# Prompt attention: the scores of two neighbouring key segments placed side by side, ahead of the first one's transposes

## The chip, the core and the metric

The kernel runs on one core of one Trainium2 chip. The metric is device time in microseconds (us) of one launch, median of several runs. Engines are named as in the profile: PE is TensorE's matmul, PEld its weight load, DVE is VectorE, ACT is ScalarE, POOL is GpSimd, SP the engine that issues most DMAs.

## What is computed

One inference step of a one-layer encoder: 2048 prompt tokens and 8 streams of 16 new tokens pass through a combined input projection, differential attention (4 heads), a gated linear recurrence (4 heads), an output projection and a mixture of experts. The change touches the prompt's attention alone. There, a block of 128 queries sees all keys up to its own 64-token chunk, with two score maps to a head, whose softmaxes are subtracted:

```python
def diff_attention(q, k, v, q_pos, k_pos, lam):
    s = jnp.einsum('bqhcd,bkhcd->bhcqk', q, k) * (A_HEAD_DIM ** -0.5)   # c: two maps, d = 64
    visible = (k_pos[None, :] // CHUNK) <= (q_pos[:, None] // CHUNK)
    p = jax.nn.softmax(jnp.where(visible, s, -jnp.inf), axis=-1)
    w = p[:, :, 0] - lam * p[:, :, 1]
    return jnp.einsum('bhqk,bkhe->bqhe', w, v)
```

## The kernel before

Four parts run one after the other: `project` (input projection and recurrence), `attend_sample`, `attend_mix` and `experts`. The change lies in `attend_mix`, which takes the time from about 1121 to 1840 us of the profile.

`attend_mix` walks over 64 units, one for each of 16 query tiles and 4 heads (`UNITS`). A unit's keys are cut into segments of four blocks of 128 keys (`seg_of`): tiles 0 to 3 have one segment, 4 to 7 two, 8 to 11 three, 12 to 15 four, and the last segment is one to four blocks wide. So there are 160 segments. Each goes through this chain:

- `scores` (PE, L1660): two matmuls, one for each map, on 64 rows of the array each, into one of two PSUM tiles `sps` that are used by turns. It first waits until the exponentials of the segment before the last have read that tile (`e_ok`).
- `seg_max` (DVE, L1404), then `expo` (ACT, L1317): one exponential for each map.
- after a unit's last segment `factor` (ACT, L1324) and `factors` (DVE, L1414 to L1417), then `weigh_second` (POOL, L1262) and `weigh` (DVE, L1422) for each segment.
- `turn` (PE, L1669): one transpose for each key block into the single PSUM tile `tps`, and `copy_T` (ACT, L1333) out of it.
- `weighted` (PE, L1679): one matmul for each key block, summed into one PSUM tile `ops`; `out_row` (ACT, L1307) copies it away.

`turn` and `weighted` run two units behind `scores` (`LAG = 2`). In each unit PE also does half of an output projection (`mixing`: L1697, four matmuls of 512 columns), in a tile's fourth unit the router's logits (L1717), and in a tile's first unit two small matmuls (L1727, L1728) that wait for the routing which DVE works out at the end of the unit before (`route`, to L1498).

Every engine's order is written out by hand, unit by unit, and each engine takes its own list strictly in order. ACT's list for a unit with four segments is: `out_row`; `copy_T` of segment 0; then `expo` 0, `copy_T` 1, `expo` 1, `copy_T` 2, `expo` 2, `copy_T` 3, `expo` 3; then `factor` and, in some units, row statistics. DVE's is `factors` of the unit before, `seg_max` 0, `seg_max` 1, `weigh` 0 of the unit before, and so on by turns. The change leaves both as they are.

Of the kernel before, what the change touches and what calls it, by code (L numbers as in the profile page):

```python
# [86 lines left out]
def wait(eng, sem, value):  # L87

    if not isinstance(value, int) or value > 0:
        eng.wait_ge(sem, value)  # L90
# [918 lines left out]
def attend_mix(nc, dr, consts, keep, pre):  # L1009
# [19 lines left out]
    def count(u):  # L1029
        return len(SEGS[u]) if 0 <= u < NU else 0  # L1030
# [5 lines left out]
    def head(u):  # L1036
        h = UNITS[u][1]
        return slice(h * P, (h + 1) * P)
# [4 lines left out]
    with ExitStack() as ctx:  # L1043
# [604 lines left out]
        def _(pe):  # L1648
            def scores(u, s):
                p, hd = UNITS[u]  # L1650
                n = FIRST[u] + s
                k0, kw = SEGS[u][s]
                if hd == 0 and s == 0:
                    pe.wait_ge(q_in[p % 2], 16 * (p // 2) + 16)
                if hd == 0 and s == 0 and p in GROUPS:
                    pe.wait_ge(t_in[GROUPS.index(p)], 32)
                wait(pe, e_ok, n - 1)
                for c in range(2):
                    r = slice(64 * c, 64 * c + 64)
                    mm = pe.matmul(sps[n % 2][:, c, 0:kw * P], q[r, p % 2, head(u)], k[r, k0:k0 + kw, head(u)], start=True, stop=True)  # L1660
                mm.then_inc(s_ps, 1)

            def turn(u, s):
                n = FIRST[u] + s
                k0, kw = SEGS[u][s]
                pe.wait_ge(w_ok, n + 1)
                wait(pe, wt_sb, n)
                for b in range(kw):
                    mm = pe.transpose(tps[:, b * P:(b + 1) * P], p0[:, u % 3, (k0 + b) * P:(k0 + b + 1) * P], ident[:, :])  # L1669
                mm.then_inc(tg_ps, 1)  # L1670

            def weighted(u, s):
                n = FIRST[u] + s
                k0, kw = SEGS[u][s]
                if s == 0:
                    wait(pe, o_ok, u)
                pe.wait_ge(wt_sb, n + 1)
                for b in range(kw):
                    mm = pe.matmul(ops[:, 0:P], wT[:, n % 2, b * P:(b + 1) * P], v[:, k0 + b, head(u)],  # L1679
                                   start=(s == 0 and b == 0), stop=(s == count(u) - 1 and b == kw - 1))  # L1680
                mm.then_inc(pv, 1)
# [48 lines left out]
            def mixing(it, step):  # L1730
                if step < 2 and there(it - 2):
                    project_out(it - 2, 1, step)
                if step >= 2 and there(it - 1):
                    project_out(it - 1, 0, step - 2)
                if step == 3 and there(it - 3):
                    logits(it - 3)
                if step == 0 and there(it - 4):
                    ranks(it - 4)

            for u in range(4 * ROUNDS):  # L1740
                it, step = divmod(u, 4)
                cur, old = count(u), count(u - LAG)
                for s in range(max(cur, old)):
                    if s < old:
                        turn(u - LAG, s)
                    if s < cur:
                        scores(u, s)
                    if s == 0:
                        mixing(it, step)
                    if 0 < s < old:  # L1750
                        weighted(u - LAG, s - 1)
                if not max(cur, old):
                    mixing(it, step)
                if old:
                    weighted(u - LAG, old - 1)
# [511 lines left out]
```

## Time and profile before

| | |
|---|---|
| median of 3 runs | 2802.02 us (2799.67 to 2804.51) |
| the profiled execution's span | 2802.3 us |
| PE busy | 2671.6 us (95% of the span) |
| DVE, ACT, POOL busy | 1528.7, 763.7, 715.8 us |
| units of one, two, three, four segments | 1121.5 to 1198.8, to 1341.4, to 1522.7, to 1746.2 us |

A busy PE in the profile is the time in which some matmul is in flight; the idle time before an instruction is listed with the instruction on another engine that ended it. Each f32 matmul stands in the profile as two records, so a segment's scores are four records and a unit's half projection is eight.

### The profile page before, as it was taken

Reading aid. Unit: us, or ns where it says so; the run is one execution under the profiler, and the core shown is the slowest. Engines: PE = TensorE matmul, PEld = TensorE weight load, DVE = VectorE, ACT = ScalarE, POOL = GpSimd, SP = SyncE. Lnnn points to the kernel's source line nnn. Section 1 sums busy time; section 2 is a strip of 40 time slices with the busy share of each in tenths; the row PEclk is TensorE's granted clock in tenths of the full one; section 3 lists DMA queues with packets and bytes.
Section 4 is the critical chain, followed back from the end, with each engine's and each line's share of the span. In section 5 each row is a group of like instructions: output and inputs, shape, how many; then the busy total and the mean of one; then the engine's idle time right before and its main releaser. Section 6 shows DMA issues by size and latency. Waiting matters only on the chain. (4 is left out here: it accounts for less than half of the span.)

```text
span 2802.3 us, 38824 instructions
## 1 busy us (share of the span) xinstructions
PE 2671.6 (95%) x11801; PEld 1600.5 (57%) x11802; DVE 1528.7 (55%) x2880; ACT 763.7 (27%) x2102; POOL 715.8 (26%) x1000
## 2 busy tenths in 40 slices
PE   8999999999999987899999999879999999999996
PEld 6767777767777767455555555534444444444442
DVE  3455555555555555577677767644444444544443
ACT  1212222222222221555556566201111111111111
POOL 2111111111111120121222221243443434434332
PEclk9999999999999998899999999889999999999998
DMA  7000000100000018322212111579998878898883
GB/s 256 31 31 34 26 26 26 39 32 34 26 26 26 30 58 299 113 96 91 79 58 76 61 46 47 168 278 386 389 388 300 323 250 325 326 338 325 295 287 131
DMA packets 234249, 432.73 MB, mean 154 GB/s; under 512 B 32226, under 2 KB 89954, under 8 KB 234160
## 3 DMA queue, kind: packets, MB, share of 16 engines
q1 hardware_dynamic: 168688, 324.48, 32.4%
q0 software_dynamic: 30768, 94.78, 9.2%
q10 hardware_dynamic: 34704, 12.37, 1.8%
q8 instruction: 46, 0.75, 0.1%
q14 instruction: 43, 0.35, 0.0%
HBM read 324.78 MB, written 94.95 MB: 150 GB/s over the span
## 5 line engine op out<-in xcount | busy, mean ns | idle before, releaser
L686 PE MATMUL z_psum<-w_in_sb,hT 128*128 128x512 f32 x1088 | 484.6, 596 | 0.0
L680 PE MATMUL z_psum<-hT,w_in_sb 128*128 128x128 f32 x3264 | 375.4, 276 | 3.1 <-DMA w_in_sb<-in_w_in 3.1
L680 PEld LDWEIGHTS z_psum<-hT,w_in_sb 128*128 128x128 f32 x3264 | 370.4, 193 | 4.0 <-issue 4.0
L2126 PE MATMUL gate_psum<-w_in_sb,block_rows_T 128*128 x720 | 321.9, 601 | 15.4 <-DVE block_rows_T L2032 9.5
L686 PEld LDWEIGHTS z_psum<-w_in_sb,hT 128*128 128x128 f32 x1088 | 200.4, 190 | 222.0 <-issue 220.9
L2140 PE MATMUL down_psum<-w_down_sb,hidden_T 128*128 x720 | 316.3, 592 | 1.1 <-DVE hidden_T L2048 1.1
L2130 PE MATMUL up_psum<-w_in_sb,block_rows_T 128*128 x720 | 316.3, 592 | 0.0
L314 POOL TENSOR_TENSOR level_decay<-log_decay 128x256 f32<-128x256 f32 x116 | 77.1, 665 | 691.6 <-DVE level_operand L509 691.6
L1993 ACT ACTIVATE square_out<-block_out 128x1024 f32<-128x1024 f32 x45 | 46.2, 1027 | 756.2 <-issue 741.0
L1317 ACT ACTIVATE w_in_sb<-score_psum,neg_max 128x512 f32<-128x512 f32 (+3 forms) x320 | 196.9, 622 | 201.9 <-DVE neg_max L1404 201.6
L2126 PEld LDWEIGHTS gate_psum<-w_in_sb,block_rows_T 128*128 128x128 f32 x720 | 138.6, 193 | 191.5 <-issue 191.5
L1697 PE MATMUL y_psum<-w_out_sb,mix_T 128*128 128x512 f32 x512 | 237.6, 608 | 0.9 <-DVE mix_T L1443 0.5
L1262 POOL TENSOR_SCALAR w_in_sb<-w_in_sb,seg_factor,map_coef 128x512 f32<-128x512 f32 (+3 forms) x160 | 112.2, 711 | 490.8 <-DVE seg_factor L1417 490.7
L2140 PEld LDWEIGHTS down_psum<-w_down_sb,hidden_T 128*128 128x128 f32 x720 | 136.7, 190 | 173.7 <-issue 173.7
L2130 PEld LDWEIGHTS up_psum<-w_in_sb,block_rows_T 128*128 128x128 f32 x720 | 136.8, 190 | 172.2 <-issue 172.2
L1404 DVE TENSOR_REDUCE neg_max<-score_psum 128x2 f32<-128x1024 f32 (+3 forms) x160 | 170.1, 1063 | 88.8 <-PE score_psum L1660 86.1
L1884 POOL DMA_INDIRECT w_in_sb<-scratch_h,block_tokens x180 | 172.3, 957 | 81.2 <-issue 40.5
L1679 PEld LDWEIGHTS att_out_psum<-w_in_sb,weights_T 128*128 128x128 f32 x1088 | 133.5, 192 | 76.5 <-issue 60.9
L1697 PEld LDWEIGHTS y_psum<-w_out_sb,mix_T 128*128 128x128 f32 x512 | 92.8, 191 | 137.7 <-issue 131.3
L2037 DVE TENSOR_SCALAR silu_gate<-silu_gate 128x512 f32<-128x512 f32 x45 | 19.4, 432 | 276.5 <-ACT silu_gate L1980 276.5
L1679 PE MATMUL att_out_psum<-w_in_sb,weights_T 128*128 128x128 f32 x1088 | 157.2, 288 | 9.4 <-ACT weights_T L1333 9.1
L1660 PE MATMUL score_psum<-w_in_sb,att_q 64*128 64x512 f32 (+3 forms) x640 | 162.1, 584 | 2.3 <-PEq L72 1.5
(319 smaller groups left out, 3318.0 us busy)
## 6 DMA issues: line engine op xcount, KB each, us to landing
w_in_sb<-in_w_e_gate SPq DMA_DIRECT2D x32, 2048.0 KB, 13.3
w_in_sb<-in_w_e_up SPq DMA_DIRECT2D x32, 2048.0 KB
w_down_sb<-in_w_e_down SPq DMA_DIRECT2D x32, 2048.0 KB
w_in_sb<-in_w_in SPq DMA_DIRECT2D x7, 2048.0 KB, 20.6
hidden_by_lane<-hidden ACTq DMA_DIRECT2D x720, 16.0 KB
scratch_z<-z_ring SPq DMA_DIRECT2D x34, 256.0 KB, 2.0
scratch_y<-w_in_sb SPq DMA_DIRECT2D x17, 512.0 KB, 2.6
scratch_h<-h SPq DMA_DIRECT2D x17, 512.0 KB, 2.6
```

What stands on the lines that cost most here:

```text
L680: mm = pe.matmul(out[:, hd * P:(hd + 1) * P], w[:, g, c, hd * P:(hd + 1) * P], hT[:, u, c, :], start=(c == 0), stop=(c == DC - 1))
L686: mm = pe.matmul(out[:, :], hT[:, u, c, :], w[:, g, c, :], start=(c == 0), stop=(c == DC - 1))
L1262: pool.tensor_scalar(w1, w1, fac[:, u % 2, 1, s:s + 1], coef[:, 1:2], ALU.mult, ALU.mult).then_inc(w1_ok, 1)
L1317: ins = nc.scalar.activation(pr, sps[n % 2][:, c, 0:kw * P], ACT.Exp, bias=nmax[:, u % 2, c, s:s + 1], accum_out=zsum[:, u % 2, c, s:s + 1])
L1404: red(nmax[:, u % 2, :, s:s + 1], sps[n % 2][:, :, 0:kw * P], AX.X, ALU.max, negate=True).then_inc(m_ok, 1)
L1660: mm = pe.matmul(sps[n % 2][:, c, 0:kw * P], q[r, p % 2, head(u)], k[r, k0:k0 + kw, head(u)], start=True, stop=True)
L1679: mm = pe.matmul(ops[:, 0:P], wT[:, n % 2, b * P:(b + 1) * P], v[:, k0 + b, head(u)], start=(s == 0 and b == 0), stop=(s == count(u) - 1 a ...
L1697: mm = pe.matmul(bank(m, part)[:, :], mT[:, m % 2, c, :], wo[:, c, part * HW:(part + 1) * HW], start=(c == 0), stop=(c == DC - 1))
L1884: pool.indirect_dma_start(out=xg[:, u, i, :], out_offset=None, in_=dr["h2"].rearrange("t (j d) -> (t j) d", j=LANES), in_offset=bass.Indir ...
L2126: mm = pe.matmul(gps[:, :], xT[:, u, c, :], part(wg, slot, c), start=(c == 0), stop=(c == DC - 1))
L2130: mm = pe.matmul(ups[:, :], xT[:, u, c, :], part(wu, slot, c), start=(c == 0), stop=(c == DC - 1))
L2140: mm = pe.matmul(dps[:, u, half, :], aT[:, u, c, :], part(wd, slot, c, slice(half * HW, (half + 1) * HW)), start=(c == 0), stop=(c == FC - 1))
```

## The change

The loop on PE over a unit's segments no longer puts a segment's scores behind the transposes of the same number. At an even segment it first issues the scores of that segment and of the next one, if there is one, and then goes on with transposes, projection and weighted sums as before. No instruction is added or taken away, and no other engine's list changes.

```diff
                 for s in range(max(cur, old)):
+                    if s % 2 == 0:
+                        for both_s in range(s, min(s + 2, cur)):
+                            scores(u, both_s)
                     if s < old:
                         turn(u - LAG, s)
-                    if s < cur:
-                        scores(u, s)
                     if s == 0:
                         mixing(it, step)
                     if 0 < s < old:
                         weighted(u - LAG, s - 1)
```

PE in a unit with four segments (the third head of the last tile), before. `score_psum0` and `score_psum1` are the two PSUM tiles of the scores, `weights_T_psum` takes the transposes, `att_out_psum` the weighted sums, `y_psum` the projection:

```order
L1669 MATMUL weights_T_psum<-ident,w_in_sb 128x128 x4
L1660 MATMUL score_psum0<-w_in_sb,att_q 128x512 x2
L1697 MATMUL y_psum<-w_out_sb,mix_T 128x512 x4
L1669 MATMUL weights_T_psum<-ident,w_in_sb 128x128 x4
L1660 MATMUL score_psum1<-w_in_sb,att_q 128x512 x2
L1679 MATMUL att_out_psum<-w_in_sb,weights_T 128x128 x4
L1669 MATMUL weights_T_psum<-ident,w_in_sb 128x128 x4
L1660 MATMUL score_psum0<-w_in_sb,att_q 128x512 x2
L1679 MATMUL att_out_psum<-w_in_sb,weights_T 128x128 x4
L1669 MATMUL weights_T_psum<-ident,w_in_sb 128x128 x4
L1660 MATMUL score_psum1<-w_in_sb,att_q 128x512 x2
L1679 MATMUL att_out_psum<-w_in_sb,weights_T 128x128 x8
```

Every group of scores stands between transposes and something else; the last row holds the weighted sums of two segments.

PE in the same unit, with the change:

```order
L1660 MATMUL score_psum0<-w_in_sb,att_q 128x512 x2
L1660 MATMUL score_psum1<-w_in_sb,att_q 128x512 x2
L1669 MATMUL weights_T_psum<-ident,w_in_sb 128x128 x4
L1697 MATMUL y_psum<-w_out_sb,mix_T 128x512 x4
L1669 MATMUL weights_T_psum<-ident,w_in_sb 128x128 x4
L1679 MATMUL att_out_psum<-w_in_sb,weights_T 128x128 x4
L1660 MATMUL score_psum0<-w_in_sb,att_q 128x512 x2
L1660 MATMUL score_psum1<-w_in_sb,att_q 128x512 x2
L1669 MATMUL weights_T_psum<-ident,w_in_sb 128x128 x4
L1679 MATMUL att_out_psum<-w_in_sb,weights_T 128x128 x4
L1669 MATMUL weights_T_psum<-ident,w_in_sb 128x128 x4
L1679 MATMUL att_out_psum<-w_in_sb,weights_T 128x128 x8
```

The scores stand in two pairs, the second segment's ahead of the projection, and between `turn` and `weighted` of the older unit no scores stand any more.

PE in a unit with two segments (the second head of tile 5), before:

```order
L1669 MATMUL weights_T_psum<-ident,w_in_sb 128x128 x4
L1660 MATMUL score_psum0<-w_in_sb,att_q 128x512 x2
L1697 MATMUL y_psum<-w_out_sb,mix_T 128x512 x4
L1669 MATMUL weights_T_psum<-ident,w_in_sb 128x128
L1660 MATMUL score_psum1<-w_in_sb,att_q 128x256 x2
L1679 MATMUL att_out_psum<-w_in_sb,weights_T 128x128 x5
```

Here the second segment's scores stand behind the projection.

PE in the same unit, with the change:

```order
L1660 MATMUL score_psum0<-w_in_sb,att_q 128x512 x2
L1660 MATMUL score_psum1<-w_in_sb,att_q 128x256 x2
L1669 MATMUL weights_T_psum<-ident,w_in_sb 128x128 x4
L1697 MATMUL y_psum<-w_out_sb,mix_T 128x512 x4
L1669 MATMUL weights_T_psum<-ident,w_in_sb 128x128
L1679 MATMUL att_out_psum<-w_in_sb,weights_T 128x128 x5
```

Both segments' scores open the unit, and the transposes wait behind them.

## Rows read from the trace of the kernel before

**Rows 1.** Stretches: us, busy by engine (records), granted clock, DMA share, GB/s.

```profile
1121.80:1122.60 0.80, 0.71 (x8) 0.55 (x8) 0.34 (x4) 0.80 (x1) 0.80 (x7) 1.00 1.02 410
1198.80:1341.40 142.60, 135.40 (x626) 75.58 (x624) 99.72 (x307) 75.82 (x268) 29.10 (x39) 1.00 0.27 89
1341.40:1522.70 181.30, 175.35 (x882) 101.93 (x880) 132.66 (x353) 108.24 (x355) 41.03 (x55) 1.00 0.21 70
1522.70:1746.20 223.50, 216.90 (x1139) 128.96 (x1138) 162.36 (x384) 139.32 (x436) 53.01 (x71) 1.00 0.17 56
```

**Rows 2.** PE's waits, 1121 to 1800 us: total us, times, longest.

```profile
PE weights_T_psum L1669 <- DVE w_in_sb L1422: 9.3, 13, 3.5
PE att_out_psum L1679 <- ACT weights_T L1333: 9.1, 14, 2.3
PE weights_T_psum L1669 <- ACT weights_T L1333: 6.1, 10, 0.7
```

**Rows 3.** Timeline of PE, last tile's third unit: start, us, what.

```profile
1716.46 0.60 PE L1669 MATMUL weights_T_psum<-ident,w_in_sb 128*128 128x128 f32 x4
1716.99 1.13 PE L1660 MATMUL score_psum<-w_in_sb,att_q 64*128 64x512 f32 x4
1718.05 3.70 PE L1697 MATMUL y_psum<-w_out_sb,mix_T 128*128 128x512 f32 x8
...
1722.12 1.13 PE L1660 MATMUL score_psum<-w_in_sb,att_q 64*128 64x512 f32 x4
...
1724.70 1.13 PE L1660 MATMUL score_psum<-w_in_sb,att_q 64*128 64x512 f32 x4
...
1730.76 1.13 PE L1660 MATMUL score_psum<-w_in_sb,att_q 64*128 64x512 f32 x4
```

**Rows 4.** Timeline of PE after the last scores: transposes and sums alone.

```profile
1753.20 0.63 PE L1669 MATMUL weights_T_psum<-ident,w_in_sb 128*128 128x128 f32 x4
1753.67 1.06 PE L1679 MATMUL att_out_psum<-w_in_sb,weights_T 128*128 128x128 f32 x8
1754.60 0.63 PE L1669 MATMUL weights_T_psum<-ident,w_in_sb 128*128 128x128 f32 x4
```

**Rows 5.** Timeline of PE: two joined narrow segments; a lone one and its successor.

```profile
1121.85 0.71 PE L1660 MATMUL score_psum<-w_in_sb,att_q 64*128 64x128 f32 x8 [1.47 <-PEq L72]
...
1203.95 0.49 PE L1660 MATMUL score_psum<-w_in_sb,att_q 64*128 64x128 f32 x4
1204.37 1.16 PE L1679 MATMUL att_out_psum<-w_in_sb,weights_T 128*128 128x128 f32 x8
```

**Rows 6.** Timeline of PE's weight loads in the unit of rows 3.

```profile
1722.12 0.30 PEld L1660 LDWEIGHTS score_psum<-w_in_sb,att_q 64*128 64x128 f32 x4 [0.17 <-issue]
```

**Rows 7.** Timeline of PE where it waited for ACT, or ACT for it.

```profile
1549.05 1.13 PE L1660 MATMUL score_psum<-w_in_sb,att_q 64*128 64x512 f32 x4 [0.77 <-ACT w_in_sb L1317]
...
1678.90 0.63 PE L1669 MATMUL weights_T_psum<-ident,w_in_sb 128*128 128x128 f32 x4
...
1696.39 0.63 PE L1669 MATMUL weights_T_psum<-ident,w_in_sb 128*128 128x128 f32 x4 [0.69 <-ACT weights_T L1333]
```

**Rows 8.** Timeline of ACT at the same places.

```profile
1547.55 0.69 ACT L1317 ACTIVATE w_in_sb<-score_psum,neg_max 128x512 f32<-128x512 f32 x1 [1.66 <-DVE neg_max L1404]
...
1679.58 0.58 ACT L1333 COPY weights_T<-weights_T_psum 128x512 f32<-128x512 f32 x1 [2.00 <-PE weights_T_psum L1669]
...
1694.33 0.69 ACT L1317 ACTIVATE w_in_sb<-score_psum,neg_max 128x512 f32<-128x512 f32 x1 [3.60 <-DVE neg_max L1404]
...
1695.67 0.58 ACT L1333 COPY weights_T<-weights_T_psum 128x512 f32<-128x512 f32 x1
1696.13 0.71 ACT L1317 ACTIVATE w_in_sb<-score_psum,neg_max 128x512 f32<-128x512 f32 x1
```

**Rows 9.** Timeline of DVE: the end of a tile's routing.

```profile
1692.21 0.19 DVE L1498 TENSOR_TENSOR both_hot<-one_hot 128x32 f32<-128x32 f32 x1
```

**Rows 10.** Timeline of PE at the start of the stage.

```profile
1139.61 1.23 PE L1660 MATMUL score_psum<-w_in_sb,att_q 64*128 64x256 f32 x4
```

## The prediction

> **What bounds the kernel now.** I first read the stage's stretches [rows 1]. Between 1198.8 and 1746.2 us, where units have two, three and four segments, PE is busy for 135.40 of 142.60, 175.35 of 181.30 and 216.90 of 223.50 us; DVE and ACT stand at 73% and 62% or less. PE's own list sets the pace, and what it waits adds up to 7.20 + 5.95 + 6.60 = 19.75 us. The list of waits [rows 2] says for what: transposes wait for DVE's `weigh` (9.3 us) and for the copy that frees the transposes' PSUM tile (6.1), weighted sums for the same copy (9.1); the longest of them, 3.5 and 2.3 us, fall into the start of the stage. The timeline of an undisturbed unit [rows 3] gives PE's prices, from start to start: transposes of four blocks 0.53 us (1716.46 to 1716.99), a segment's scores 1.06 (to 1718.05), the projection 3.54 (what is left to 1722.12 once 0.53 for the next transposes is taken off), segment to segment 2.58 (1722.12 to 1724.70), so 0.99 for the weighted sums, and 13.77 for the unit (1716.99 to 1730.76). Nothing outside the stage changes: what is won or lost in it moves all that follows.
>
> **Part 1: joined scores.** The same 640 score records run, but the second segment of a pair moves. What a segment costs in its old place: transposes, scores and sums take 2.58 us together [rows 3]; after the last scores, transposes and sums alone go from 1753.20 to 1754.60 in 1.40 [rows 4]. So lone scores cost 1.18 us there, more than their own 1.06, since the weight loads on either side are not hidden where PE goes from full rows to 64 rows and back. What a segment costs directly behind another: the trace has that once, at the start, where units 0 and 1 stand together at full clock [rows 1]. Eight records of 128 columns are in flight for 0.71 us, four for 0.49 [rows 5], so the second segment adds 0.22, where a lone one takes 0.42 (1203.95 to 1204.37). The seam saves 0.20, and a joined wide segment costs 1.06 - 0.20 = 0.86. Gain: 1.18 - 0.86 = 0.32 us. Pairs: 16 units of two segments have one, 16 of three one, 16 of four two, 64 in all: **-20.5 us**. If seams between wide segments saved nothing, 0.12 a pair would be left, 7.7 us; that is the other bound.
>
> The loads inside a segment speak for a hidden seam: all four are issued within 0.30 us [rows 6] while the segment's matmuls are in flight for 1.13 [rows 3], so the second two, on the same rows as the first two, go in under running matmuls. The Trainium skill says otherwise in TensorE: Matmul & The Clock Gate, The mechanism: a weight load overlaps with running matmuls only where the row groups differ. By that rule the sum would lose the seam's 0.20 for each pair; here loads on the same rows do overlap, so the trace disagrees.
>
> **Part 2: waits that go.** Before, the second transposes of a unit wait for the copy of the first, which stands on ACT behind `expo` 0, which is late when DVE is late; now 1.9 us of scores stand ahead of a unit's first transposes and, in wide units, again ahead of the third. `weigh` has that much more time too, and `seg_max` 1 runs during the projection instead of after it. I count all 19.75 us as gone: **-19.75**; at worst half of it stays.
>
> **Part 3: waits that come.** A unit with four full segments, walked through with PE's prices and these links between PE and ACT: start of transposes to copy 0.68 (1678.90 to 1679.58), start of copy to the PE work that needs it 0.72 (1695.67 to 1696.39), copy to next exponential 0.46 (to 1696.13), one segment's exponentials 1.34 (1694.33 to 1695.67), their start to the scores that they release 1.50 (1547.55 to 1549.05) [rows 7, 8]. PE's entry and exit between full and 64 rows are 0.06 each here (half of 0.12), transposes alone 0.47 and sums 0.93 [rows 4].
> Time 0 is the end of the unit before. Scores 0 and 1 to 1.98; transposes 0 to 2.51; projection to 6.05; transposes 1 to 6.52; sums 0 to 7.45; scores 2 from 7.51. Scores 3 need `expo` 1. That stands on ACT behind the copy of transposes 1, which stand behind the projection: copy at 6.05 + 0.68 = 6.73, `expo` 1 at 7.19, scores 3 at 8.69 instead of 8.37; they end at 9.75. Transposes 2 to 10.28, their copy at 10.49, `expo` 2 at 10.95, sums 1 to 11.21, transposes 3 to 11.68, sums 2 to 12.61. The copy of transposes 3 stands behind `expo` 2: 12.29. Sums 3 start at 13.01 instead of 12.61 and end at 13.94. Without a wait the unit would be 13.77 - 2 x 0.32 = 13.13, so the new waits cost 0.81: 16 units, **+13.0**. In narrower units the exponentials shrink as PE's work does, so I keep the figure.
> The next unit is not held up: its second scores need `expo` 3, which starts at 12.75 on ACT and releases at 14.25; they come at 13.94 + 1.12 = 15.06.
> In three-segment units scores 2 need only `expo` 0, which is done before 6 if DVE is on time. It is not in a tile's first unit: after the routing's last operation `expo` 0 starts 2.12 us later (1692.21 to 1694.33) [rows 8, 9], so scores 2 can follow 3.62 after that operation. If that operation ends just as the projection does, PE reaches scores 2 after 0.45 (small matmuls) + 0.47 + 0.93 + 0.06 = 1.91. Four units of up to 1.7: **+3**, an estimate from these rows, and **+1** for the two-segment units, whose last sums need the copy of transposes 1 (1.40 after their start, while PE is there after 0.47 + 0.93 = 1.40: even). If the sixteen three-segment units and sixteen four-segment ones each waited for one more segment of exponentials, 1.34 each, the cost would be 43 us more; if the copies kept ahead everywhere, nothing.
>
> **Part 4: the start.** In one-segment units the same work stands in another order and costs the same. Only while the pipeline fills, where PE waits for `weigh` (up to 3.5 us [rows 2]), scores move into that wait: the first projection no longer stands behind the scores of 1139.61, in flight for 1.23 us [rows 10]. The rest of the fill is a chain over DVE and ACT that the change leaves: **-1.2**.
>
> **Sum.** -20.5 - 19.75 + 13.0 + 3 + 1 - 1.2 = -24.5 us. From the profiled span of 2802.3 that gives 2777.8; the span stands 0.3 above the median of 2802.02, so I forecast **2777 us** (0.9% faster). A measurement of this kernel can tell about 0.2% from no change, 5.6 us here: 2796.4 to 2807.6 counts as the same.
>
> **Rivals.**
> - *Seams not hidden.* The second scores load their weights in the open, as at any lone segment. Price: 64 x 0.20 = 12.8; time 2790. The Trainium skill's sentence above would have it so. Against it: the eight joined records and the four loads [rows 5, 6]. Chance 0.08.
> - *Gain handed to ACT.* PE's list gets shorter, but a unit's end is set by the alternating list of copies and exponentials, in two- and three-segment units as well, so waits of the old size stay and new ones come: -20.5 - 10 + 26 + 4 - 1.2 = -2; time 2800. For it: the walk already ends on that list. It also covers a pair that does not stand together in time, because its second scores wait for the unit before (slack 0.8 us in the walk). Chance 0.13.
> - *`expo` 0 behind the projection* (slower). `seg_max` 0 waits on DVE behind `factors` of the unit before, which needs the last exponentials, now the latest thing in a unit. Once `expo` 0 starts later than 6.73 - 1.34 = 5.39 into the unit, it pushes the copy of transposes 1 and all behind it. If that costs one `expo`, 1.34 us, in each of 32 wide units: +43, time 2820. In the walk the last exponentials end 0.15 into the next unit (12.75 + 1.34 = 14.09), `factors` and `seg_max` add some 2.5, so there are over 2 us of slack outside a tile's first unit. Chance 0.12.
> - *No new waits*: -41, about 2761. ACT's list speaks against it. Chance 0.05.
>
> **Chances and range.** The forecast, with its own range of 2764 to 2794, has 0.62. The range 2764 to 2802 takes in the unhidden seams and most of the second rival and leaves out the last two. Faster: 0.62 + 0.08 + 0.05 and a little of the second rival, 0.78; same 0.10; slower 0.12.
>
> **What would show it.** Right: pairs of scores as one group of eight records, wide ones in flight for about 1.13 + 0.86 = 2.0 us; four-segment units near 13.9, two-segment ones shorter by 0.3 and without waits; a new wait of scores for the exponentials, about 0.3 us in four-segment units; waits of sums for the copy there of about 0.4; transposes that wait for `weigh` gone. Wrong: a pair that takes 2 x 1.06; waits of scores for exponentials in three-segment units outside a tile's first one; a larger total of PE's idle time in the three stretches than 19.75. A change elsewhere than in this stage would be wrong too.

## The result, and the profile after

The changed kernel takes 2760.78 us (median of 4 runs, 2759.61 to 2762.20) beside 2802.38 for the kernel before: a ratio of 0.9851, 95% interval 0.9837 to 0.9865. In a second set of runs it was 2760.42 against 2802.32, 0.9848 (0.9832 to 0.9864). The forecast of 2777 had the direction; the gain is 41.6 us where 24.5 were summed, and the time lies 3 us below the range.

| us | before | after | forecast change | measured change |
|---|---|---|---|---|
| span of the profiled execution | 2802.3 | 2757.9 | -24.5 | -44.4 |
| units of one segment | 77.1 | 75.1 | -1.2 | -2.0 |
| of two | 142.6 | 124.8 | -11.3 | -17.8 |
| of three | 181.3 | 167.4 | -8.1 | -13.9 |
| of four | 223.3 | 215.8 | -3.8 | -7.5 |

A stretch runs here from its first scores to those of the next, read from the trace, and the last one to the first projection behind it; the last column is the difference. The forecast by stretch is the prediction's sum split up: 16 pairs, 16 pairs and 32 pairs at 0.32, the listed idle of [rows 1], and the waits of part 3. What is left of the span's difference, 3.2 us, lies ahead of the stage and behind it; the medians differ by 41.6.

Stretches of two, three and four segments after, which answer to [rows 1]:

```profile
core 0: us, PE busy (x) PEld busy (x) DVE busy (x) ACT busy (x) POOL busy (x), PEclk, DMA share, GB/s
1195.60:1320.40 124.80, 124.05 (x625) 76.26 (x624) 104.31 (x326) 75.94 (x271) 29.10 (x39) 1.00 0.31 103
1320.40:1487.80 167.40, 165.50 (x883) 102.58 (x882) 129.11 (x338) 109.55 (x355) 42.19 (x55) 1.00 0.23 75
1487.80:1703.60 215.80, 208.50 (x1141) 130.46 (x1141) 163.93 (x389) 137.89 (x437) 59.77 (x71) 1.00 0.18 58
```

Length less PE's busy time is its idle time: 0.75, 1.90 and 7.30 us, 9.95 in all where it was 19.75. That is 9.8 us less idle and 29.4 us less busy, for the same matmuls at the same clock: most of the gain is booked as PE having worked less.

PE's waits in the whole stage after, against [rows 2] (total us, times, longest):

```profile
PE att_out_psum L1679 <- ACT weights_T L1333: 8.3, 20, 3.1
PE score_psum L1660 <- ACT w_in_sb L1317: 6.4, 11, 1.2
...
PE weights_T_psum L1669 <- DVE w_in_sb L1422: 1.3, 1, 1.3
```

The transposes' 13 waits for `weigh` have become one, at the start, and their waits for the copy are gone. What came is what part 3 named: scores that wait for the exponentials (L1317), and sums that wait for the copy, twenty instead of fourteen, the longest of them (3.1 us) while the pipeline fills.

Timeline of PE after, the last tile's third unit, the same as in [rows 3] (start, us, what, idle before it and what ended that):

```profile
1674.08 1.99 PE L1660 MATMUL score_psum<-w_in_sb,att_q 64*128 64x512 f32 x8
1676.00 0.66 PE L1669 MATMUL weights_T_psum<-ident,w_in_sb 128*128 128x128 f32 x4
1676.49 3.60 PE L1697 MATMUL y_psum<-w_out_sb,mix_T 128*128 128x512 f32 x8
1679.93 0.60 PE L1669 MATMUL weights_T_psum<-ident,w_in_sb 128*128 128x128 f32 x4
1680.37 1.06 PE L1679 MATMUL att_out_psum<-w_in_sb,weights_T 128*128 128x128 f32 x8
1681.35 2.33 PE L1660 MATMUL score_psum<-w_in_sb,att_q 64*128 64x512 f32 x8
1683.61 0.66 PE L1669 MATMUL weights_T_psum<-ident,w_in_sb 128*128 128x128 f32 x4
1684.10 1.06 PE L1679 MATMUL att_out_psum<-w_in_sb,weights_T 128*128 128x128 f32 x8
1685.03 0.63 PE L1669 MATMUL weights_T_psum<-ident,w_in_sb 128*128 128x128 f32 x4
1685.49 1.06 PE L1679 MATMUL att_out_psum<-w_in_sb,weights_T 128*128 128x128 f32 x8
1686.76 1.16 PE L1679 MATMUL att_out_psum<-w_in_sb,weights_T 128*128 128x128 f32 x8 [0.21 <-ACT weights_T L1333]
1687.85 1.99 PE L1660 MATMUL score_psum<-w_in_sb,att_q 64*128 64x512 f32 x8
```

From scores to scores this unit takes 13.77 us, as long as before to the hundredth: what the two pairs saved, the two waits took. The second pair takes 2.26 us to the next operation and the first 1.92, so scores 3 waited 0.34; nothing is listed for it, since the group only looks longer in flight (2.33 against 1.99). The last two groups of sums take 2.36 us to the next scores, where the same sixteen records take 1.93 when nothing waits (in e8, below): sums 3 cost 0.43, of which the profile lists 0.21.

### The profile page after: what moved, and what is told of

Same layout as the page of the kernel before. It is cut to its first block and busy times, and to the rows that moved or that the text cites. A ratio compares the mean times of both kernels' runs of the same rounds, so it can differ in the third digit from the quotient of the medians.

```text
span 2757.9 us, 38824 instructions
## 1 busy us (share of the span) xinstructions
PE 2640.9 (96%) x11801; PEld 1603.3 (58%) x11802; DVE 1529.4 (55%) x2880; ACT 762.9 (28%) x2102; POOL 723.7 (26%) x1000
## 5 line engine op out<-in xcount | busy, mean ns | idle before, releaser
L314 POOL TENSOR_TENSOR level_decay<-log_decay 128x256 f32<-128x256 f32 x116 | 77.1, 664 | 691.6 <-DVE level_operand L509 691.6
L1262 POOL TENSOR_SCALAR w_in_sb<-w_in_sb,seg_factor,map_coef 128x512 f32<-128x512 f32 (+3 forms) x160 | 119.0, 753 | 440.1 <-DVE seg_factor L1417 440.1
L1697 PE MATMUL y_psum<-w_out_sb,mix_T 128*128 128x512 f32 x512 | 231.1, 595 | 0.4 <-DVE mix_T L1443 0.4
L1317 ACT ACTIVATE w_in_sb<-score_psum,neg_max 128x512 f32<-128x512 f32 (+3 forms) x320 | 197.5, 627 | 68.7 <-DVE neg_max L1404 61.4
L1660 PE MATMUL score_psum<-w_in_sb,att_q 64*128 64x512 f32 (+3 forms) x640 | 150.2, 572 | 8.7 <-ACT w_in_sb L1317 6.4
L1679 PE MATMUL att_out_psum<-w_in_sb,weights_T 128*128 128x128 f32 x1088 | 147.1, 279 | 8.4 <-ACT weights_T L1333 8.3
L2059 DVE SCALAR_TENSOR_TENSOR block_out<-down_psum,block_gates,w_in_sb 128x512 f32<-128x512 f32 x90 | 63.5, 746 | 159.3 <-PE down_psum L2141 150.2
L2039 DVE RECIPROCAL silu_gate<-silu_gate 128x512 f32<-128x512 f32 x45 | 150.9, 3353 | 1.5
```

The costliest lines, as they stand in the source:

```text
L1317: ins = nc.scalar.activation(pr, sps[n % 2][:, c, 0:kw * P], ACT.Exp, bias=nmax[:, u % 2, c, s:s + 1], accum_out=zsum[:, u % 2, c, s:s + 1])
L1697: mm = pe.matmul(bank(m, part)[:, :], mT[:, m % 2, c, :], wo[:, c, part * HW:(part + 1) * HW], start=(c == 0), stop=(c == DC - 1))
L2039: chain.after(nc.vector.reciprocal(sg[:, :], sg[:, :]))
```

## The experiments

The stretches of each, in us (measured as above), and the time of the whole:

| kernel | two | three | four | sum | median | ratio to before (95%) |
|---|---|---|---|---|---|---|
| before | 142.6 | 181.3 | 223.3 | 547.2 | 2802.4 | |
| after | 124.8 | 167.4 | 215.8 | 508.0 | 2760.8 | 0.9851 (0.9837 to 0.9865) |
| ahead, alone (e1) | 139.7 | 174.8 | 215.4 | 529.9 | 2783.6 | 0.993 (0.9913 to 0.9947) |
| early, split (e2) | 130.3 | 172.0 | 213.1 | 515.4 | 2769.3 | 0.9871 (0.9855 to 0.9888) |
| joined, behind (e3) | 125.5 | 170.8 | 214.3 | 510.6 | 2765.7 | 0.9865 (0.9848 to 0.9881) |
| ACT pairs (e5) | 129.1 | 171.8 | 211.0 | 511.9 | 2763.9 | 0.9851 (0.9835 to 0.9868) |
| first pair only (e4) | 124.8 | 167.3 | 208.7 | 500.8 | 2754.6 | 0.9828 (0.9812 to 0.9845) |
| ACT pairs, wide (e6) | 124.9 | 167.3 | 210.9 | 503.1 | 2755.0 | 0.9828 (0.9812 to 0.9845) |
| the same, split (e7) | 124.9 | 167.3 | 211.0 | 503.2 | 2754.5 | 0.9829 (0.9812 to 0.9845) |
| after, short exponentials (e8) | 125.4 | 167.3 | 205.9 | 498.6 | (2792.3) | |
| before, short maxima and exponentials (e9) | 135.5 | 172.7 | 213.0 | 521.2 | (2904.0) | |

In e8 and e9 the attention's values are others, and the experts' part takes longer (from the end of the stretches to the end, 1097 and 1184 us instead of 1054); another routing of the tokens would explain that, which no run shows. Of these two only the stretches are read.

**The two halves of the edit (e1, e2).** e1 puts each segment's scores ahead of its transposes and joins nothing:

```diff
-                    if s % 2 == 0:
-                        for both_s in range(s, min(s + 2, cur)):
-                            scores(u, both_s)
+                    if s < cur:
+                        scores(u, s)
                     if s < old:
                         turn(u - LAG, s)
```

> Scores stand ahead of the transposes of their own number, but each segment by itself: nothing is joined. Theory after the result (a joined pair saves 0.40 us of PE, the rest of the gain is waits that go): the 64 joins are lost, 64 x 0.40 = 25.6 us, and some of the new waits of four-segment units (6 to 7 us) go with them, so about 2781 us (2776 to 2790). Rival (the place ahead of the transposes brings the gain, joining brings none): 2758 to 2766 us.

2783.6, inside the theory's range, but in part for another reason: PE still has some 12 us of listed idle in the three stretches, 5.8 of it sums that wait for the copy, which the theory did not count. e2 moves the second scores forward too, but keeps the transposes between the two:

```diff
-                    if s % 2 == 0:
-                        for both_s in range(s, min(s + 2, cur)):
-                            scores(u, both_s)
+                    if s % 2 == 0 and s < cur:
+                        scores(u, s)
                     if s < old:
                         turn(u - LAG, s)
+                    if s % 2 == 0 and s + 1 < cur:
+                        scores(u, s + 1)
                     if s == 0:
```

> As changed, but the transposes of the older unit's segment s stand between the two segments' scores: both scores are still early (ahead of the projection), yet not joined. Theory (0.40 us for each of 64 joins): 2761 + 25.6 = 2786 us, less what the new waits hide of it, so 2779 to 2787. Rival (seams between segments save nothing, early scores are all): 2758 to 2765 us.

2769.3 missed both. The stretches of e2:

```profile
1198.70:1329.00 130.30, 130.11 (x625) 75.21 (x624) 104.80 (x329) 76.55 (x271) 29.45 (x39) 1.00 0.30 99
1329.00:1501.00 172.00, 171.28 (x883) 101.92 (x882) 129.08 (x338) 109.41 (x355) 42.19 (x55) 1.00 0.23 73
1501.00:1714.10 213.10, 212.53 (x1140) 128.60 (x1140) 163.03 (x387) 141.67 (x437) 59.83 (x71) 1.00 0.18 59
```

PE still waits 1.5 us in all, and no seam is saved; yet 31.8 us are won. The waits that e2 took away had been listed with 19.75 - 1.5 = 18.3. Either the new order makes the work itself cheaper, or a wait costs more than is listed for it; e9 was made to tell.

**Ahead of the first transposes or behind them (e3).**

```diff
+                    if s < old:
+                        turn(u - LAG, s)
                     if s % 2 == 0:
                         for both_s in range(s, min(s + 2, cur)):
                             scores(u, both_s)
-                    if s < old:
-                        turn(u - LAG, s)
```

> Pairs of scores joined, but behind the first transposes, as in the kernel before. Theory: the joins stay, and part of the old waits of transposes for weights and for the copy comes back, about half of the 20 us of idle time of before: 2770 us (2764 to 2780), with waits of L1669 listed again in two- and three-segment units. Rival (joining is all, the place is nothing): 2757 to 2763 us.

2765.7, inside the theory's range. The pair's place ahead of the transposes is worth 0.7 us in the two-segment stretch and 3.4 in the three-segment one, and costs 1.5 in the widest. With the pair behind, transposes wait for the copy again, not in two-segment units, as the theory also had it, but in the first units of tiles 9 to 15, once in each:

```profile
PE weights_T_psum L1669 <- ACT weights_T L1333: 8.2, 7, 1.6
```

**ACT's order (e5, e6, e7).** e5 is the changed kernel with `expo` 1 right behind `expo` 0, so that scores 3 are released sooner:

```diff
-                    if 1 <= s <= cur:
+                    if s == 1:
+                        for both_s in range(0, min(2, cur)):
+                            expo(u, both_s)
+                    if 3 <= s <= cur:
                         expo(u, s - 1)
```

> As changed, and on ScalarE the exponentials of a unit's segment 1 stand right behind those of segment 0, ahead of the copy of transposes 1. Theory (the new waits come from that copy standing ahead of the second exponentials): scores 3 of four-segment units no longer wait, 16 x 0.3 to 0.5 us, so 2754 us (2750 to 2758), and no wait of L1660 for exponentials in four-segment units. Rival (the list of ScalarE is not what holds them, another copy or exponential is late in its place): 2759 to 2764 us.

The time is the rival's, but the stretches show two effects that cancel: four segments win 4.8 us, two and three lose 4.3 and 4.4. In the narrower units the copy now stands behind two exponentials, and PE waits for it there (two and three segments):

```profile
PE att_out_psum L1682 <- ACT weights_T L1333: 4.1, 5, 1.3
PE weights_T_psum L1672 <- ACT weights_T L1333: 3.3, 4, 1.2
```

So e6 keeps the edit for units of four segments (`if cur == 4`, else the old list), and e7 also splits the second pair there:

```diff
-                    if s % 2 == 0:
-                        for both_s in range(s, min(s + 2, cur)):
+                    if s == 0:
+                        for both_s in range(0, min(2, cur)):
                             scores(u, both_s)
+                    if s == 2 and s < cur:
+                        scores(u, s)
                     if s < old:
                         turn(u - LAG, s)
+                    if s == 2 and s + 1 < cur:
+                        scores(u, s + 1)
```

> The changed kernel with one more edit on ACT, in units of four segments alone: the exponentials of segment 1 stand right behind those of segment 0, ahead of the first copy of transposes but one. Theory (what is left of PE's waits in four-segment units comes from scores 3 that wait for these exponentials): the four-segment stretch goes from 215.8 to about 211, as in the kernel that had the edit in all units, and the narrower units stay at 124.9 and 167.3, where that kernel lost 4.3 and 4.5; time 2756 (2754 to 2758). Rival (the gain there only made up for what the narrower units had left behind): the stretch stays at 215 to 216, time 2760 to 2762.

> The last kernel with scores 3 no longer joined to scores 2 but behind the transposes of segment 2, in units of four segments. Theory (joining the second pair is worth nothing there, because the sums and scores behind it wait for ACT): the four-segment stretch takes 209 to 212 us, time 2754 to 2757, the same as with the joined pair within 2 us. Rival (with the exponentials of segment 1 early, nothing is waited for any more, so that the seam of the second pair counts in full): 0.32 us for each of sixteen units more than the last kernel, 5.1 us slower than it.

Both came out as their theories had it, 210.9 and 211.0 in the widest stretch and 2755.0 and 2754.5 us. Joined or split makes no difference in sum, but it does in kind: 5.4 us idle with the pair joined (the first row, e6), 1 us more work and 4.5 idle with it split (the second, e7).

```profile
1492.40:1703.30 210.90, 205.48 (x1140) 131.46 (x1140) 163.30 (x388) 137.59 (x437) 59.75 (x71) 1.00 0.18 60
```

```profile
1487.90:1698.90 211.00, 206.47 (x1141) 129.67 (x1141) 163.11 (x388) 140.52 (x437) 59.86 (x71) 1.00 0.18 60
```

**Only the first pair joined (e4),** run beside the changed kernel:

```diff
-                    if s % 2 == 0:
-                        for both_s in range(s, min(s + 2, cur)):
+                    if s == 0:
+                        for both_s in range(0, min(2, cur)):
                             scores(u, both_s)
+                    if 2 <= s < cur:
+                        scores(u, s)
                     if s < old:
```

> The changed kernel once more, beside the three others of this set, so that they can be compared with it on one chip. Expected by every theory: a ratio to the kernel before of 0.985, about 2761 us, with 124.9, 167.3 and 215.8 us in the stretches of two, three and four segments.

> The changed kernel with the first two segments of a unit joined as there, but with scores 2 and 3 each alone, ahead of the transposes of the same number. Units of one to three segments are as in the changed kernel; only the sixteen units of four segments differ. Theory (in wide units a joined second pair brings nothing, since what the seam saves is waited for ACT's exponentials again): the four-segment stretch stays within 213 to 217 us (215.8 in the changed kernel), time 2758 to 2762. Rival (my prediction's part 1: each joined pair is worth 0.32 us there too, 16 pairs, and waits stay as they are): the stretch takes 221, time 2766.

The changed kernel came out as the first time. Of e4, both theories missed: with the second pair apart and later the widest stretch is not equal or longer but 7.1 us shorter, 208.7.

```profile
1489.30:1698.00 208.70, 206.40 (x1141) 129.38 (x1141) 162.23 (x384) 142.51 (x435) 59.75 (x71) 1.00 0.18 60
```

So the second pair of a wide unit costs more than it saves. At 2754.6 us e4 is, with e6 and e7, the fastest here, 0.2% under the changed kernel's 2760.4 in the same set.

**What the new waits cost (e8), what the old ones cost (e9).** e8 leaves PE's list and shortens ACT's:

```diff
+                ke = kw * P // 2 if count(u) == 4 and s in (1, 2) else kw * P
...
-                    ins = nc.scalar.activation(pr, sps[n % 2][:, c, 0:kw * P], ACT.Exp, bias=nmax[:, u % 2, c, s:s + 1],
+                    ins = nc.scalar.activation(pr[:, 0:ke], sps[n % 2][:, c, 0:ke], ACT.Exp, bias=nmax[:, u % 2, c, s:s + 1],
```

> The changed kernel with the exponentials of segments 1 and 2 of four-segment units taken over half of their columns (left out: the other half of these exponentials, so the attention's values there are not the reference's). PE's list and the two joined pairs are as in the changed kernel; only ACT is shorter, by about 0.7 us for each of the two segments. Theory (a joined pair is worth 0.40 to 0.44 us everywhere; in four-segment units ACT's lateness, through scores 3 and sums 3, gives back about 0.9 us a unit, though only 7.3 us of waits are listed there): the last tile's third unit falls from 13.77 to about 12.9 and the four-segment stretch from 215.9 to 201 to 204 us. Rival A (waits cost what is listed): 208 to 209. Rival B (a second joined pair costs PE itself more than two lone ones): 213 or more.

205.9: below what listed waits alone would give (208.5) and above the theory's 201 to 204, since 3.4 us of waits stay listed, all of them in the tiles' first units. The unit shown above, in e8:

```profile
1667.62 0.66 PE L1670 MATMUL weights_T_psum<-ident,w_in_sb 128*128 128x128 f32 x4
1668.11 3.60 PE L1698 MATMUL y_psum<-w_out_sb,mix_T 128*128 128x512 f32 x8
1671.55 0.60 PE L1670 MATMUL weights_T_psum<-ident,w_in_sb 128*128 128x128 f32 x4
1671.99 1.06 PE L1680 MATMUL att_out_psum<-w_in_sb,weights_T 128*128 128x128 f32 x8
1672.97 1.99 PE L1661 MATMUL score_psum<-w_in_sb,att_q 64*128 64x512 f32 x8
1674.89 0.66 PE L1670 MATMUL weights_T_psum<-ident,w_in_sb 128*128 128x128 f32 x4
1675.38 1.06 PE L1680 MATMUL att_out_psum<-w_in_sb,weights_T 128*128 128x128 f32 x8
1676.31 0.63 PE L1670 MATMUL weights_T_psum<-ident,w_in_sb 128*128 128x128 f32 x4
1676.78 2.00 PE L1680 MATMUL att_out_psum<-w_in_sb,weights_T 128*128 128x128 f32 x16
1678.71 1.99 PE L1661 MATMUL score_psum<-w_in_sb,att_q 64*128 64x512 f32 x8
1680.63 0.33 PE L1670 MATMUL weights_T_psum<-ident,w_in_sb 128*128 128x128 f32 x1
```

From transposes to transposes it takes 1680.63 - 1667.62 = 13.01 us, 0.76 less than in the changed kernel, where the two waits came to 0.34 + 0.43 = 0.77. The second pair takes 1.92 (1672.97 to 1674.89) where it took 2.26, and nothing waits.

e9 is the kernel before with its PE list untouched, and DVE and ACT shortened:

```diff
+                ke = kw * P // 2 if count(u) > 1 else kw * P
...
-                    ins = nc.scalar.activation(pr, sps[n % 2][:, c, 0:kw * P], ACT.Exp, bias=nmax[:, u % 2, c, s:s + 1],
+                    ins = nc.scalar.activation(pr[:, 0:ke], sps[n % 2][:, c, 0:ke], ACT.Exp, bias=nmax[:, u % 2, c, s:s + 1],
...
+                ke = kw * P // 2 if count(u) > 1 else kw * P
-                red(nmax[:, u % 2, :, s:s + 1], sps[n % 2][:, :, 0:kw * P], AX.X, ALU.max, negate=True).then_inc(m_ok, 1)
+                red(nmax[:, u % 2, :, s:s + 1], sps[n % 2][:, :, 0:ke], AX.X, ALU.max, negate=True).then_inc(m_ok, 1)
```

> The kernel before, with the row maxima and the exponentials taken over half of each segment's columns in all units of two or more segments (left out: the other half of these maxima and exponentials, so the attention's values are not the reference's). PE's list is that of the kernel before, with lone scores behind the transposes; only DVE and ACT are shorter, so that its waits should go. They are listed with 19.75 us in the stretches of two, three and four segments, which take 547.2 us together. Theory (a wait costs PE some 0.3 us more than its listed idle, and short ones are not listed at all, as the kernel with the scores split suggests, which needs 515.5 us): 515 to 520 us. Rival (a wait costs what is listed, and the split's further gain comes from its order): 527 to 529. If waits of more than 3 us are still listed, the run decides nothing.

```profile
1199.00:1334.50 135.50, 133.98 (x625) 75.30 (x624) 85.65 (x307) 66.02 (x268) 29.22 (x39) 1.00 0.28 93
1334.50:1507.20 172.70, 172.34 (x884) 101.30 (x882) 110.82 (x354) 92.37 (x354) 41.18 (x55) 1.00 0.23 74
1507.20:1720.20 213.00, 213.00 (x1137) 127.88 (x1137) 131.23 (x383) 116.69 (x434) 54.72 (x71) 1.00 0.18 59
```

521.2, just past the theory's range and far from the rival's. Listed idle falls by 17.9 us (19.75 to 1.88), the time by 26.0, with the same matmuls in the same order. In single units, from projection to projection, the kernel before (third unit of tile 11, second and third of tile 13, third of the last tile):

```profile
1498.98:1510.89 11.91, 11.37 (x58) 6.47 (x56) 9.44 (x27) 7.65 (x25) 2.26 (x3) 1.00 0.01 2
1590.83:1604.49 13.66, 12.62 (x66) 7.19 (x64) 10.08 (x24) 7.90 (x24) 2.80 (x4) 1.00 0.34 116
1604.49:1617.48 12.99, 12.95 (x69) 7.51 (x67) 9.51 (x22) 7.85 (x26) 2.80 (x4) 1.00 0.00 0
1718.05:1731.82 13.77, 13.77 (x74) 8.11 (x72) 9.75 (x22) 7.98 (x23) 3.01 (x4) 1.00 0.00 1
```

and the same four in e9:

```profile
1484.12:1495.31 11.19, 11.19 (x59) 6.45 (x57) 7.35 (x23) 6.08 (x23) 2.27 (x3) 1.00 0.01 2
1571.03:1583.38 12.35, 12.35 (x66) 7.12 (x64) 8.21 (x24) 6.45 (x25) 2.81 (x4) 1.00 0.36 129
1583.38:1596.06 12.68, 12.68 (x69) 7.44 (x67) 7.63 (x22) 6.51 (x26) 2.81 (x4) 1.00 0.00 0
1692.13:1705.90 13.77, 13.77 (x74) 8.11 (x72) 8.13 (x22) 6.94 (x25) 3.03 (x4) 1.00 0.00 1
```

The last unit, which never waited, takes 13.77 in both, so shorter work on ACT and DVE doesn't quicken PE by itself. The first has 0.54 idle and loses 0.72, the second 1.04 and 1.31, the third 0.04 and 0.31.

## Why the prediction missed

| term of the sum | forecast | measured |
|---|---|---|
| part 1, joined scores | -20.5 | about -25 |
| part 2, waits that go | -19.75 | -26 (e9), -27 to -30 (e2), about -33 by difference |
| part 3, waits that come | +17 | about +19 |
| part 4, the start | -1.2 | -2.0 |

**Part 2 is the step that failed.** "I count all 19.75 us as gone" was right about the waits and wrong about their price, and so was the bound: "at worst half of it stays" opens it upward only. The listed idle begins when the last matmul in flight has ended, not when PE could have issued the next. e9 shows 26.0 us for 17.9 listed, 0.2 more for each of 37 listed waits, with e9's remaining ones not yet counted; some waits are not listed at all (0.31 us in the third unit above). e2 says the same more fully. Where nothing waits, its order costs as much as the old one or a little less: the last tile's third unit takes 13.73 us in e2 and 13.77 before and in e9, those of tiles 7, 11 and 13 take 8.60, 11.15 and 12.59 in e2 and 8.60, 11.19 and 12.68 in e9.

```profile
1687.39:1701.12 13.73, 13.73 (x75) 8.15 (x73) 10.46 (x17) 9.69 (x32) 4.44 (x6) 1.00 0.00 1
```

At 0.04 to 0.09 a unit its order is worth 2 to 4 us over 48 units; the rest of its 31.8, some 27 to 30 (an estimate from these units), is what the waits of 18.3 listed had cost. The trace of before had this. In the first of those units:

```profile
1504.10 1.16 PE L1679 MATMUL att_out_psum<-w_in_sb,weights_T 128*128 128x128 f32 x8
1505.80 0.63 PE L1669 MATMUL weights_T_psum<-ident,w_in_sb 128*128 128x128 f32 x4 [0.54 <-ACT weights_T L1333]
1506.36 1.13 PE L1660 MATMUL score_psum<-w_in_sb,att_q 64*128 64x512 f32 x4
```

The sums take 1.70 us to the next operation, not the 0.99 that part 1 itself used, and the transposes behind the wait 0.56, not 0.53: 0.74 lost, 0.54 listed. The Trainium skill's page TensorE: Matmul & The Clock Gate, under Step-by-step: what each phase is for, says that a matmul's drain overlaps the filling of the next one, which an isolated matmul can't have; these rows agree with it, since what a wait adds beyond its idle is of the size of the part in flight that stood hidden before (1.16 in flight against 0.99 apart, so 0.17, where 0.20 was added).

**Part 1 had the seam right and the row changes too small.** The joined pair takes 1.92 us against 2 x 1.06, so 0.20 is saved, as [rows 5] said of narrow ones. In the first pair of the unit shown after the change, the second segment's loads (the two rows of two; each segment uses both 64-row halves) go in 0.54 and 0.96 us into a group that is in flight for 1.99:

```profile
1674.08 0.30 PEld L1660 LDWEIGHTS score_psum<-w_in_sb,att_q 64*128 64x128 f32 x4
1674.62 0.19 PEld L1660 LDWEIGHTS score_psum<-w_in_sb,att_q 64*128 64x128 f32 x2 [0.24 <-ACT w_in_sb L1317]
1675.04 0.19 PEld L1660 LDWEIGHTS score_psum<-w_in_sb,att_q 64*128 64x128 f32 x2 [0.24 <-issue]
```

The rest of a pair's gain was put at 0.12, from the drain [rows 4]. In e8 two pairs and all else save 13.77 - 13.01 = 0.76, 0.38 a pair, 0.18 without the seam: transposes take 0.49 behind scores and 0.44 or 0.47 elsewhere, where each took 0.53, and the projection takes 3.44 behind transposes instead of 3.54 behind scores, a row change that the drain doesn't have. For 16 pairs in two-segment units the gain is 0.39 each (8.60 in e9, 8.21 after, third unit of tile 7), in three-segment ones 0.44 (11.19 to 10.75, third unit of tile 11), in four-segment ones 0.38 for 32: 25.4 us. e2 beside the changed kernel, where the join alone differs and neither waits, gives the same: 8.60 to 8.21 and 11.15 to 10.75 in those two units.

**Part 3 was right in the units that it walked.** The walk put scores 3 at 0.32 late and sums 3 at 0.40, and a unit at 13.94 with 0.81 of new waits; the rows show 0.34 and 0.43, a unit of 13.77 and 0.76 by e8. Over twelve units that is some 9 us; the tiles' first units lose more, an estimate of 1.1 to 1.9 each (their length against e9's, less two pairs), about 6. With 3 us in three-segment units and 1 in two-segment ones (1.90 and 0.75 idle, at e9's 1.45 for 1) that makes about 19. Part 2's 33 is what these leave of the 39.2 us that the three stretches lost (39.2 - 25.4 + 19); e9's 26 was measured by itself. Part 4 has its sign: the first stretch takes 77.0 to 77.4 us in kernels that run the old order in it and 74.6 to 76.1 in those with the changed one, a spread too wide to tell its size.

**The rivals.** *Seams not hidden*: out; a second segment's loads go in under running matmuls on the same rows. So the rule of the Trainium skill that the prediction weighed (same page, The mechanism: overlap only where the row groups differ) does not hold for these loads, by 0.20 us a pair; the same section names the background weight buffer as a second case in which a load is pulled ahead, and these rows would fit that. *Gain handed to ACT*: in four-segment units alone, and with the walk's size; in narrower units 2.5 us of waits are listed, 1.8 of them new ones of scores in the first units of tiles 9 to 11. *`expo` 0 behind the projection*: it happens, but in seven units and not in 32. In the first units of tiles 9 to 15 `expo` 0 starts 5.90 to 6.92 us after the unit's first scores, past the rival's 5.39; in the other 25 at 4.8 or before. In tile 12's first unit, whose scores begin at 1487.76, scores 2 and 3 then wait 0.68 and 0.70:

```profile
1494.68 0.69 ACT L1317 ACTIVATE w_in_sb<-score_psum,neg_max 128x512 f32<-128x512 f32 x1 [3.59 <-PE weights_T_psum L1669]
1496.18 1.13 PE L1660 MATMUL score_psum<-w_in_sb,att_q 64*128 64x512 f32 x4 [0.68 <-ACT w_in_sb L1317]
1498.00 0.49 PE L1660 MATMUL score_psum<-w_in_sb,att_q 64*128 64x128 f32 x4 [0.70 <-ACT w_in_sb L1317]
```

What that costs is part of the 19 us: about 3 in three-segment units and what the wide first units lose beyond the 0.76 of the others. *No new waits*: its 2761 is the time that came, but not for its reason. New waits of some 19 us came, and two terms that were too small by 18 covered them; e8, where most of those in four-segment units are taken away, is another 9.9 us down. Of the signs listed ahead, the groups of eight records (1.99 us), the unit near 13.9, the two new waits and the end of those for `weigh` showed; two-segment units became shorter by 0.39, not 0.3.

**Why the second pair doesn't pay.** In the last tile's third unit e4 takes 13.29 us, the changed kernel 13.77, e8 13.01: splitting the second pair costs 0.28, leaving it joined costs 0.76 of waits. Its second scores want `expo` 1, which stands on ACT behind the copy of transposes 1, which PE issues only after the projection. With e6's order on ACT the scores come in time in the last tile's third unit (1.99 us in flight) and the sums wait for the copy instead (14 times, 3.0 us listed). From projection to projection, fifteen of the sixteen steps of the widest stretch are shorter in e4, by 0.25 to 0.88 us, and one, in the last tile's first unit, is 0.09 longer.

## What to carry to other kernels

Price a wait on PE by start to start, against the same operations where nothing waits, not by the idle time listed: here 1.45 us were lost for each listed one (e9), and waits that the matmuls in flight covered were listed as work. Joining matmuls that use the same rows paid twice here, at their seam and at the row changes that disappear on either side, as long as the engine that frees their PSUM tile gets there first; walk through one unit on both engines to see where it does not, and join only there where it does.

## What the runs showed that was not expected

- A busy share of 100% did not mean that PE lost nothing: the unit of 12.99 us above has 12.95 busy, and takes 12.68 once ACT and DVE are ahead.
- The projection's eight records take 3.44 us behind transposes and 3.54 behind scores, though its own weights and rows are the same.
- The stretches repeat far better than the whole time: that of three segments is 167.3 us in six traces of kernels that share its order (after, twice, e4, e6, e7, e8), while single runs of one kernel spread over up to 6.8 us (e3). Where an edit touches one stretch, its length settles what the time can't.
